# Feed-forward stage of a hybrid backbone block: plain fp32 value and down products, convolution read from PSUM, one split weight in three

## The diff under test

In the 32 feed-forward tiles only the gate weights are still split. Value and down products are single fp32 matmuls on the weight as loaded, the value product over 128 columns, in place of products of parts. All low parts are made by VectorE and GpSimd only clears one tile. There are four slots for parts and six for raw weights. A raw slot of a gate (or merge) weight is free after its low part, one of a value or down weight after its product. ScalarE makes two taps of the convolution straight from PSUM, VectorE seven from PSUM, cut at the row ends, and the padded image is gone.

```diff
-        SLOTS_W, AHEAD = 5, 3
-        w = WeightSlots(nc, sh, ctx, "m", SLOTS_W, SLOTS_W)
+        SLOTS_W, RAW_SLOTS, AHEAD = 4, 6, 3
+        w = WeightSlots(nc, sh, ctx, "m", SLOTS_W, RAW_SLOTS)
...
+        SPLIT = [n for n, (kind, _) in enumerate(JOBS) if n < MERGE or kind == "gate"]
+        split_no = {n: i for i, n in enumerate(SPLIT)}
+        FIRST_TAPS, LATER_TAPS = (4, 1), (0, 2, 3, 5, 6, 7, 8)
...
+        def high(e, i):
+            if i >= len(SPLIT):
+                return
+            n, slot = SPLIT[i], i % SLOTS_W
+            raw = n % RAW_SLOTS
+            e.wait_ge(w.loaded[raw], 16 * (n // RAW_SLOTS) + 16)
+
+            if i >= SLOTS_W:
+                e.wait_ge(mm_ok, SPLIT[i - SLOTS_W] + 1)
+            e.activation(w.hi[:, slot], w.raw[:, raw], ACT.Copy).then_inc(w.hi_ok[slot], 1)
...
         @block.sync
         def _(e):
             for n, (kind, i) in enumerate(JOBS):
-                slot = n % SLOTS_W
-                wait(e, w.lo_ok[slot], n // SLOTS_W)
-                e.dma_start(w.raw[:, slot], source(kind, i)).then_inc(w.loaded[slot], 16)
+                raw, before = n % RAW_SLOTS, n - RAW_SLOTS
+                if before in split_no:
+                    e.wait_ge(w.lo_ok[split_no[before] % SLOTS_W], split_no[before] // SLOTS_W + 1)
+                elif before >= 0:
+                    e.wait_ge(mm_ok, before + 1)
+                e.dma_start(w.raw[:, raw], source(kind, i)).then_inc(w.loaded[raw], 16)
...
         @block.gpsimd
         def _(e):
             e.memset(wide[:], 0.0).then_inc(zero, 1)
-            e.memset(img[:], 0.0).then_inc(zero, 1)
-            for n in range(len(JOBS)):
-                if not by_vector(n):
-                    low(e, n)
...
+            def value_job(n):
+                t = JOBS[n][1]
+                raw = n % RAW_SLOTS
+                e.wait_ge(w.loaded[raw], 16 * (n // RAW_SLOTS) + 16)
+
+                wait(e, f_ok, t - 2)
+                for k in range(KT):
+                    mm = e.matmul(ps_v[t % 3][:, 0:OUT], w.raw[:, raw, k], hw[:, k, GRID_W:GRID_W + OUT], start=(k == 0), stop=(k == KT - 1))
+                mm.then_inc(mm_ok, 1)
+
             def down_job(n):
...
+                raw = n % RAW_SLOTS
+                e.wait_ge(w.loaded[raw], 16 * (n // RAW_SLOTS) + 16)
+                e.wait_ge(f_ok, t + 1)
+                rows = w.raw[:, raw].rearrange("p k n -> p (k n)")
+                for half in range(2):
+                    mm = e.matmul(ps_d[half][:], f[:, t % 3], rows[:, half * 512:half * 512 + 512], start=(t == 0), stop=(t == FF_TILES - 1))
                 mm.then_inc(mm_ok, 1)
...
+            image = lambda t: ps_g[t % 2][:, 0:OWN].rearrange("p (a b) -> p a b", b=GRID_W)
+
             def convolve(t):
 
                 b = t % 2
...
+                e.wait_ge(first_taps, 2 * t + 2)
+                for i, at in enumerate(LATER_TAPS):
+                    dy, dx = at // 3, at % 3 - 1
+                    to = slice(max(0, -dx), GRID_W - max(0, dx))
+                    src = image(t)[:, dy:dy + ROWS_OUT, to.start + dx:to.stop + dx]
+                    acc = cacc[:, b, i % 2, :, to]
+                    wt = sh.par[:, P_FFN_DW + at * FF_TILES + t:P_FFN_DW + at * FF_TILES + t + 1]
+                    if i >= 2:
+                        e.wait_ge(tap, len(LATER_TAPS) * t + i - 1)
+                    e.scalar_tensor_tensor(out=acc, in0=src, scalar=wt, in1=acc, op0=ALU.mult, op1=ALU.add).then_inc(tap, 1)
+                e.wait_ge(tap, len(LATER_TAPS) * (t + 1))
+                e.tensor_tensor(cacc[:, b, 0], cacc[:, b, 0], cacc[:, b, 1], ALU.add).then_inc(conv_ok, 1)
 
             def product(t):
...
+                if t >= 3:
+                    e.wait_ge(mm_ok, job_no["down", t - 3] + 1)
+                e.tensor_tensor(f[:, t % 3], ge[:, t % 2], ps_v[t % 3][:, 0:OUT], ALU.mult).then_inc(f_ok, 1)
 
             for n in range(MERGE, len(JOBS)):
                 kind, t = JOBS[n]
-                if n + AHEAD < len(JOBS) and by_vector(n + AHEAD):
-                    low(e, n + AHEAD)
                 if kind == "gate":
+                    low(e, split_no[n] + AHEAD)
                     convolve(t)
...
-            def image(t):
+            def begin_convolution(t):
+                b = t % 2
                 e.wait_ge(mm_ok, job_no["gate", t] + 1)
 
...
+                wait(e, ge_ok, t - 1)
+                for i, at in enumerate(FIRST_TAPS):
...
             for n in range(MERGE, len(JOBS)):
                 kind, t = JOBS[n]
-                if n + AHEAD < len(JOBS):
-                    high(e, n + AHEAD)
                 if kind == "gate":
-                    image(t)
+                    begin_convolution(t)
+                    high(e, split_no[n] + AHEAD)
                     if t in RESIDUAL_AT:
                         residual_rows(RESIDUAL_AT.index(t))
                 if kind == "val":
-                    if t:
-                        gelu(t - 1)
-                    if t == FF_TILES - 1:
-                        gelu(t)
+                    gelu(t)
```

More of the change, by code:

```diff
@@ L1781, in merge_and_ffn @@
         sem = sh.sem
-        SLOTS_W, AHEAD = 5, 3
-        w = WeightSlots(nc, sh, ctx, "m", SLOTS_W, SLOTS_W)
-        W2 = GRID_W + 2
+        SLOTS_W, RAW_SLOTS, AHEAD = 4, 6, 3
+        w = WeightSlots(nc, sh, ctx, "m", SLOTS_W, RAW_SLOTS)
         ROWS_OWN = OWN // GRID_W
@@ L1804, in merge_and_ffn @@
         gain = sb("m_gain", [P, D])
-        img = sb("m_img", [P, 2, ROWS_OWN, W2])
         cacc = sb("m_cacc", [P, 2, 2, ROWS_OUT, GRID_W])
         ge = sb("m_ge", [P, 2, OUT])
-        f2 = sb("m_f2", [P, 2, 2, OUT])
-        f = sb("m_f", [P, 2, OUT])
-        f_hi, f_lo = sb("m_f_hi", [P, 2, OUT], F32R), sb("m_f_lo", [P, 2, OUT], F32R)
+        f = sb("m_f", [P, 3, OUT])
         rows_in = lambda tile, i: tile[:, 4 * i:4 * i + 4].rearrange("p k n -> p (k n)")
@@ L1829, in merge_and_ffn @@
         diag_ok, gain_ps, gain_ok, ht_ps, ht_ok = (sem(f"m_{x}") for x in ("diag_ok", "gain_ps", "gain_ok", "ht_ps", "ht_ok"))
-        gate_ok, tap, ge_ok, f2_ok, f_ok, f_hi_ok, f_lo_ok = (
-            sem(f"m_{x}") for x in ("gate_ok", "tap", "ge_ok", "f2_ok", "f_ok", "f_hi_ok", "f_lo_ok"))
+        first_taps, tap, conv_ok, ge_ok, f_ok = (sem(f"m_{x}") for x in ("first_taps", "tap", "conv_ok", "ge_ok", "f_ok"))
         fss_ok, fln_ok, frs_ok, res_ok = (sem(f"m_{x}") for x in ("fss_ok", "fln_ok", "frs_ok", "res_ok"))
@@ L1846, in merge_and_ffn @@
         RESIDUAL_AT = (4, 5)
-        TAPS = 10
+        SPLIT = [n for n, (kind, _) in enumerate(JOBS) if n < MERGE or kind == "gate"]
+        split_no = {n: i for i, n in enumerate(SPLIT)}
+        FIRST_TAPS, LATER_TAPS = (4, 1), (0, 2, 3, 5, 6, 7, 8)
         def source(kind, i):
@@ L1854, in source, with low @@
             return io["w_up"][("gate", "val").index(kind) * FF_TILES + i]
[L1857 to L1871, removed]
+        def high(e, i):
[7 more added lines that the diff above has]
+            e.activation(w.hi[:, slot], w.raw[:, raw], ACT.Copy).then_inc(w.hi_ok[slot], 1)
+        def low(e, i):
+            if i >= len(SPLIT):
+                return
+            slot, raw = i % SLOTS_W, SPLIT[i] % RAW_SLOTS
+            e.wait_ge(w.hi_ok[slot], i // SLOTS_W + 1)
+            e.tensor_tensor(w.lo[:, slot], w.raw[:, raw], w.hi[:, slot].bitcast(F32), ALU.subtract).then_inc(w.lo_ok[slot], 1)
         @block.sync
@@ L1942, in residual_rows @@
                 tr.then_inc(ht_ps, 1)
[L1944 to L1965, removed]
@@ new lines, in gate_job @@
+            def gate_job(n):
+                t = JOBS[n][1]
+                i = split_no[n]
+                slot = i % SLOTS_W
+                e.wait_ge(w.lo_ok[slot], i // SLOTS_W + 1)
+                if t < 2:
+                    e.wait_ge(gain_ok, t + 1)
+                wait(e, conv_ok, t - 1)
+                for k in range(KT):
+                    if t == 0:
+                        e.wait_ge(v_ok, k + 1)
+                    for m, (wt, part_of_v) in enumerate(((w.hi, v_hi), (w.lo, v_hi), (w.hi, v_lo))):
+                        mm = e.matmul(ps_g[t % 2][:, 0:OWN], wt[:, slot, k], part_of_v[:, k], start=(k == 0 and m == 0),
+                                      stop=(k == KT - 1 and m == 2))
+                mm.then_inc(mm_ok, 1)
@@ L1982, in _ @@
                 kind, t = JOBS[n]
[L1983 to L1986, removed]
+                {"gate": gate_job, "val": value_job, "down": down_job}[kind](n)
                 if kind == "gate" and t in RESIDUAL_AT:
@@ L2015, in _ @@
             for k in range(KT):
-                if k == KT // 2 and by_vector(0):
+                if k == KT // 2:
                     low(e, 0)
@@ L2019, in _ @@
             for n in range(1, AHEAD):
-                if by_vector(n):
-                    low(e, n)
+                low(e, n)
             for n in range(MERGE):
-                if by_vector(n + AHEAD):
-                    low(e, n + AHEAD)
```

(35 more changed lines are left out.)

## The computation

```python
mix = (g_dn * (y_dn @ w_branch_dn[l]) + g_lru * (y_lru @ w_branch_lru[l])) @ w_out[l]
h = h + gate_rows(rmsnorm(mix, g_post_mix[l]), m_c[2], m_x[2], n_cur)
u = modulate(rmsnorm(h, g_pre_ffn[l]), m_c[3], m_c[4], m_x[3], m_x[4], n_cur)
f_gate, f_val = jnp.split(u @ w_up[l], 2, axis=-1)
f_gate = ffn_dwconv(f_gate, ffn_dw[l], n_cur, rows) + ffn_dw_b[l]   # 3x3 depthwise on a 16 x 64 grid
f = jax.nn.gelu(f_gate) * f_val
h = h + gate_rows(rmsnorm(f @ w_down[l], g_post_ffn[l]), m_c[5], m_x[5], n_cur)
```

## Baseline

| | |
|---|---|
| time, median of 3 runs | 2220.73 us (2220.53 to 2248.31) |
| span of the profiled execution | 2219.2 us, slowest of 8 cores (2195.6 to 2219.2) |
| busy share of the span | TensorE 74%, VectorE 62%, ScalarE 41%, GpSimd 45% |
| 2000 to 2050 us of the span | TensorE 38.61 us busy, VectorE 44.52, ScalarE 18.08, GpSimd 24.13; granted clock 0.83; DMA 156 GB/s |
| one gate product, 24 matmuls of 256 columns, at full clock | 2.88 us |
| one high part on ScalarE (L1866), mean of one | 1046 ns |
| one low part on GpSimd (L1871), mean of one | 2454 ns |

### Its profile

How to read it: one execution, slowest core, us unless ns; L and a number is a source line. 1 busy time by engine, 2 the same in 40 slices (tenths; PEclk the granted TensorE clock), 3 DMA queues, 4 the chain that set the end, 5 groups by cost and what they waited for, 6 DMA issues and landing times. The chain is left out here.

```text
span 2219.2 us, 27216 instructions; the slowest of 8 cores (2195.6 to 2219.2 us)
## 1 busy us (share of the span) xinstructions
PE 1646.2 (74%) x10350; PEld 1451.5 (65%) x10350; DVE 1377.4 (62%) x2001; ACT 898.8 (41%) x1501; POOL 1000.0 (45%) x613
## 2 busy tenths in 40 slices
PE   6787777777859666665178898888888687787876
PEld 3447666666748555553067887887887586676775
DVE  1542445555427888888435655665656374998886
ACT  3311333333334444444335555554454246333333
POOL 0106444444338666662145655555555131454443
PEclk9888888888979888887579999999999697888887
DMA  7643212221132111100223003012000362444441
GB/s 243 211 137 105 74 64 74 79 79 60 41 118 83 51 54 50 48 29 8 72 76 101 12 11 96 15 41 68 13 15 1 93 209 78 152 152 161 152 162 67
DMA packets 68192, 186.03 MB, mean 84 GB/s; under 512 B 10544, under 2 KB 33200, under 8 KB 64864
## 3 DMA queue, kind: packets, MB, share of 16 engines
q1 hardware_dynamic: 57696, 158.05, 22.6%
q10 hardware_dynamic: 10368, 26.25, 3.3%
HBM read 162.69 MB, written 21.58 MB: 83 GB/s over the span
## 5 line engine op out<-in xcount | busy, mean ns | idle before, releaser
L1306 POOL TENSOR_TENSOR d_am<-d_at,d_level 128x512 fp32r<-128x512 f32 (+1 forms) x224 | 257.8, 1167 | 309.9 <-PE d_ps_x L1398 178.3
L1871 POOL TENSOR_TENSOR m_w_lo<-m_raw,m_w_hi 128x1024 fp32r<-128x1024 f32 x76 | 186.1, 2465 | 254.7 <-ACT m_w_hi L1866 254.5
L1552 DVE TENSOR_TENSOR d_tt<-d_tt,d_ps_x 128x512 fp32r<-128x512 f32 (+1 forms) x192 | 123.8, 651 | 174.1 <-PE d_ps_x L1407 172.7
L619 PE MATMUL p_ps_d<-u_hi,p_w_hi 128*128 128x396 f32 (+3 forms) x640 | 199.9, 312 | 11.4 <-POOL p_w_lo L518 11.4
L619 PE MATMUL p_ps_d<-u_hi,p_w_lo 128*128 128x396 f32 (+3 forms) x640 | 197.4, 308 | 0.0
L619 PE MATMUL p_ps_d<-u_lo,p_w_hi 128*128 128x396 f32 (+3 forms) x640 | 196.5, 307 | 0.0
L921 PE MATMUL l_ps_g<-l_xc,l_wg 128*128 128x512 f32 (+1 forms) x192 | 89.2, 624 | 124.9 <-ACT l_r L1056 124.9
L1714 ACT ACTIVATE d_ut<-d_ps_u 128x512 fp32r<-128x512 f32 (+1 forms) x192 | 107.4, 571 | 183.5 <-PE d_ps_u L1412 176.7
L1709 ACT ACTIVATE d_xs<-d_ps_x 128x512 fp32r<-128x512 f32 (+1 forms) x224 | 124.9, 573 | 118.2 <-PE d_ps_x L1398 97.5
L909 PE MATMUL l_ps_d<-u_hi,l_w_hi 128*128 128x256 f32 (+3 forms) x448 | 137.9, 308 | 21.3 <-POOL l_w_lo L518 15.2
L1407 PE MATMUL d_ps_x<-d_xs,d_ut 128*128 128x256 f32 x720 | 125.2, 299 | 38.0 <-ACT d_xs L1709 37.0
(11 more groups left out here) (330 smaller groups left out, 4925.5 us busy)
## 6 DMA issues: line engine op xcount, KB each, us to landing
m_raw<-in_w_up SPq DMA_DIRECT2D x64, 512.0 KB, 3.5
p_raw<-in_w_in SPq DMA_DIRECT2D x32, 512.0 KB, 3.6
l_raw<-in_w_in SPq DMA_DIRECT2D x32, 512.0 KB, 3.6
m_raw<-in_w_down SPq DMA_DIRECT2D x32, 512.0 KB, 3.5
a_ada_w<-in_w_ada SPq DMA_DIRECT2D x14, 1024.0 KB, 9.2
m_raw<-in_w_merge SPq DMA_DIRECT2D x24, 512.0 KB, 4.7
g_ada_w<-in_w_ada SPq DMA_DIRECT2D x10, 1024.0 KB, 10.4
d_rbt<-decay_scratch SPq DMA_DIRECT2D x60, 128.0 KB, 4.2
```

What stands on the lines that cost most here:

```text
L619: mm = e.matmul(ps_d[no % 3][:, 0:width], wt[:, slot, k, :], u[:, k, c0:c0 + width], start=(i == 0), stop=(i == 3 * KT - 1))
L1306: e.tensor_tensor(by_two(am[half][:, l % 2], n), by_two(at[half], n), spread(level_mask[:, s:s + n // 2, l, :]), ALU.mult).then_inc(am_ok[ ...
L1552: e.tensor_tensor(tt[half][:, 0:n], tt[half][:, 0:n].bitcast(F32), of4(ps_x[half])[:, 0:n], ALU.add).then_inc(tt_ok[half], 1)
L1871: e.tensor_tensor(w.lo[:, slot], w.raw[:, slot], w.hi[:, slot].bitcast(F32), ALU.subtract).then_inc(w.lo_ok[slot], 1)
```

## Timing with the edit

New time over old: 1.0707, so slower.

The changed kernel takes 2377.31 us, median of 4 runs (2373.86 to 2406.53), against 2220.63 us for the kernel before, measured beside it. The ratio is 1.0707, 95% interval 1.0689 to 1.0725: slower by 7%, about 157 us. The profiled execution spans 2372.1 us on the slowest core. (In some executions one die ran at a lower clock and took longer, 2406.53 among them, the only one of the kernel before beside the first four experiments, two of the three with the split behind the product and three of the six of the changed kernel taken again; the ratios and the experiments' times are of the others, and 2220 us is the mark for all.)

A forecast was written before the change was run, and what follows sets the result against it. A loop of loads, split, taps and products was to bound each tile at 16.3 us; 29 tiles and the last three give 497 against 324, 173 more, less about 5 in the merge part: 2388 us, range 2310 to 2435.

The forecast's parts named there:

- TensorE at full clock would need 6.4 us a tile: Feed-forward tiles: gate product 2.9 us, eight value products 1.75, two down products 1.75; TensorE stays near 6.4 us.
- VectorE held up by GpSimd before, and freed of it: Feed-forward tiles: a VectorE tap took 2.5 us instead of 0.34; without GpSimd VectorE has about 4 us a tile.
- Two loads: Loop of the loads, after the end of value product t: two loads together take about 5 us, one alone 3.5.
- High and low part: Loop of the loads, once the weight has landed: high part 1.05 us, low part 1.3 us.
- Taps to the start of the down product: Loop of the loads, behind the split: taps, sum, product and handovers take 3 us.
- Down and value product: Loop's end on TensorE: down t-1 and value t+1 take 3.5 us at full clock, up to 7 after idling.
- the last term: Down and value product in the loop: 3.5 us at full clock, up to 7 after TensorE idles over 5 us.
- The 324: Kernel before, feed-forward stage: 32 tiles following each other at 10.1 us, about 324 us in all.
- The 497: Changed kernel, feed-forward stage: twenty-nine tiles give 473 us, the last three about 24, together 497.
- The two ends of a round, 13.9 and 17.4: One round of the load loop: 13.9 us with down and value at full clock, 17.4 if they take 7.
- the 16.3 between them: Time taken for one round of the load loop, one tile, in twenty-nine of the feed-forward tiles: 16.3 us.
- The merge part: Merge part of the kernel: without GpSimd it gives back about 5 us.

The follow-up runs named there:

- the first four experiments: Changed kernel with split two tiles ahead, 2155.67 us; eight raw slots, 2245.97; split behind the product, 2137.47; 40 idle matmuls a tile, 2399.37.

## Afterwards

### Why the prediction was right

The prediction said 2388 us, between 2310 and 2435, and slower; the kernel takes 2377 us against 2221.

**Main cause.** In each feed-forward tile but the last three VectorE must make the low part of the gate weight of three tiles ahead before it may do this tile's taps. That weight is nine jobs ahead (a job is one weight block; before, the split ran three jobs ahead with five slots), there are six raw slots, loads are issued in order, and the load ahead of it needs the slot of this tile's value weight. So the taps wait for: value product done, two loads landed, weight split; and the next value product waits for the down product, which waits for those taps. One round is one tile, 16.2 us on core 4 against 10.1 before. With the split two tiles ahead instead of three, nothing else changed, a tile takes 7.9 us and the kernel 2155.67. With the split moved behind the product, with the same slots and loads, 7.5 us and 2137.47. With eight raw slots, where only the down product and one load are in the round, 11.8 us and 2245.97. In each of the three one edge of the loop was moved and the time went where the loop puts it, while the fp32 products and the taps from PSUM stayed in all of them.

**TensorE at full clock would need 6.4 us a tile: right to 0.2 us.** The prediction took 2.9 us for the gate product, 1.75 us for the two fp32 down products of 512 columns and 1.75 for the eight value products of 128. At full clock the traces have 2.87, 1.95 (up to the end of its last matmul) and 1.80. The split version had needed six and sixteen matmuls for down and value, 1.47 and 1.92, so plain fp32 costs TensorE 0.2 to 0.4 us a tile here and saves the splitting.

**VectorE held up by GpSimd before, and freed of it: right, and off the path.** A tap, 2500 ns at worst before, is 333 to 349 ns; seven take 1.81 us. VectorE's wait between two tiles grew to 13.60 us, so the gain bought nothing until the loop was cut. The Trainium skill, "SBUF — State Buffer", section "SBUF: two separate sides", says that a VectorE operation with two SBUF inputs and a GpSimd operation that reads SBUF shut each other out for the whole instruction. By that rule the tap of 2500 ns had waited for a low part on GpSimd (2454 ns mean), and the trace agrees: the tap from 1996.02 to 1998.52 us ended 0.14 us behind a low part on GpSimd that ran from 1995.98 to 1998.38. The taps alone do not prove it, since they now read PSUM in place of a second tile in SBUF, but an instruction of the merge part does that is the same in both kernels and has two SBUF inputs (core 4, before and after; ns min/median/max):

```profile
L1997 DVE TENSOR_TENSOR m_yl_lo<-m_yl,m_yl_hi x8: 408/1389/2622, 1776.0 to 1799.4; 128x256 fp32r<-128x256 f32 x8
...
L1994 DVE TENSOR_TENSOR m_yl_lo<-m_yl,m_yl_hi x8: 416/418/419, 1773.8 to 1793.6; 128x256 fp32r<-128x256 f32 x8
```

With GpSimd idle none of the eight is slow.

**Terms of the round** (measured on core 4 between 1950 and 2280 us). Two loads: predicted 5, measured 5.1 in the mean for the second (4.3 to 6.3) from its issue to its landing, behind 0.37 for the first issue. High and low part: 2.35, measured 2.3. Taps to the start of the down product: 3, measured 2.5. Down and value product: between 3.5 and 7, measured 3.7 and 2.2 in the mean (3.4 to 3.75 and 1.8 to 3.0). Together 16.1.

**The clock.** The prediction gave the last term the whole span between both clocks, because in the trace before the first down products after 3.70 us of waiting took 1.19 us against 0.70. The down product did run at the 1.2 GHz level all or most of the way (3.3 to 3.75 us, against 1.95 where 60 added matmuls left TensorE 1.3 us of waiting or less), in each tile, after 6.6 to 10.1 us of waiting (over 5 had been forecast); the value product behind it began at that level in many rounds and ended at 2.4 GHz (1.8 to 3.0 us for it, 1.80 at the upper level). In the stretch from 1960 to 2020 us the granted clock is 0.73 on core 4, and 0.94 with the split two tiles ahead. The Trainium skill, "TensorE: Matmul & The Clock Gate", section "HAM oscillation — how this bites in real kernels", tells of a loop whose wait for data lets the clock fall in every pass; this trace shows it once a tile. Filling the wait with 60 matmuls whose result nobody reads took 2.1 us off a tile and 22 us, 1%, off the kernel; with 40, which left about 4 us of the wait, most down products stayed slow and the kernel took 2399.37 us. Of the 6 us by which a tile got longer the clock is about a third, what the filling itself cost not counted.

**The sum, and where luck helped.** The prediction put the tiles at 324 us before and 497 after, 173 more. From the first gate product to the end of the last down product core 4 has 335 before and 484 after, 149 more; core 3, the slowest of the changed kernel, has 495, 160 more. The 324, 32 steps of 10.1, lacks 11 us: the trace has 306.6 from VectorE's first product to its last, 22.8 ahead of that and 5.7 behind. The 497 was 29 rounds of 16.3 and 24 for the last tiles; core 4 has 27 steps of 16.1 between products, 435, and 49 for the start and the end, so the rounds were 38 too much, the rest 25 too little, and 13 too much is left. The two ends of a round, 13.9 and 17.4, were worked out; the 16.3 between them was not, and that it lies within 0.2 of the measured round is luck. The merge part was to give 5 us back; by core it came between 22.0 us earlier and 11.9 later, so that term is not shown.

**What stays open.** Why the loads land when they do. By core, the median for the value and gate weights is 4.5 to 5.0 us in the changed kernel, 5.3 to 5.7 with the split two tiles ahead, where twice the bytes per second move (201 to 206 GB/s against 88 to 105), and 5.1 to 5.7 in the run with 40 added matmuls a tile, where they do not. On one chip, 60 added matmuls a tile lengthened the median by about 0.4 us; what else moves it, the chip, the spread of the loads over the cores or TensorE's own reads, no run separates. With the split two tiles ahead the landing, 6.1 to 6.8 us in the rounds of core 4, is still its longest piece, and TensorE is busy 51 to 53 of 60 us: the loop, now over two tiles, and not TensorE sets the 7.9 us.

### What to carry to other kernels

How far ahead a weight is split is worth nothing by itself: count, in jobs of the load queue, how far ahead its load is, and compare with the slots. If it is further than the slots reach, a load waits for a product of this very tile, and whatever stands behind the split in an engine's order waits with it; then split less far ahead, or place the split behind the tile's own work: here that turned 7% slower into 3% and 4% faster. Look for this loop whenever a change lets a buffer go only after its product, or stretches, in jobs, how far ahead an engine works: here the split still ran "three ahead", but three split weights were now nine jobs.

### What the runs showed of the hardware

- Of two loads of 512 KB issued 0.4 us apart, the second landed 4.3 to 7.8 us after its issue (median 5.3) in the middle of the changed kernel's stage, all cores; one alone landed after 3.3 to 5.5 us (median 3.5).
- In the middle of the stage, all cores: after waits of up to 1.3 us, with 60 matmuls added, every down product ran at the upper clock level (1.88 to 1.96 us); after the 6.6 to 10.1 us of the changed kernel each took 3.3 us or more. In between, with 40 added, both occur: of 17 after 2.0 to 2.6 us of waiting 11 ran at the upper level, of 59 after 3.8 to 4.6 us one did.
- A tap of 126 or 128 columns from PSUM takes VectorE 340 ns (median), as much as one of 128 from SBUF.
- With GpSimd at work on low parts, a VectorE subtraction of 256 columns with two SBUF inputs took up to 2622 ns; with GpSimd idle, 416 to 419.
